# Gates and branch merges of a hybrid encoder block by token, merged state turned to channel rows

## The edit

The eight gate blocks and the eight merges use `by_token` in place of `by_channel`. The merged state then has tokens on its rows, so 32 transposes of 128 by 128 on PE (`turn_merged`, four calls of eight) put it into PSUM with channels on its rows, and ACT and DVE split it from there. Two calls stand inside the last merge, two ahead of chunks 4 and 6 of the first pass of the output projection. The accumulators of the output projection move to banks 4 to 7, those of the routing to banks 0 to 3.

```diff
--- before.py
+++ after.py
@@ -66,7 +66,7 @@
 MIX_FROM, GDN_AGAIN, ATT_FROM = 3, 10, 16
 CONV = ("q", "k", "v")
 TAPS = 5
-TOKEN_MAJOR = ("z", "av")
+TOKEN_MAJOR = ("z", "av", "ga", "gd")
 
 
 LEVELS = 6
@@ -400,7 +400,7 @@
         block_out = sem("block_out")
         gdn_sem = {e: sem(f"gdn_{e}") for e in ("dve", "act", "pool", "pe")}
         att_sem = {e: sem(f"att_{e}") for e in ("dve", "act", "pool", "pe")}
-        merge_dve, merge_pool = sem("merge_dve"), sem("merge_pool")
+        merge_dve, merge_pool, merged_turned = sem("merge_dve"), sem("merge_pool"), sem("merged_turned")
         x_again, out_dve = sem("x_again"), sem("out_dve")
         route_in, turned_read = sem("route_in"), sem("turned_read")
         route_pe, route_dve, route_act = sem("route_pe"), sem("route_dve"), sem("route_act")
@@ -828,6 +828,19 @@
                     att_stage(i, s)
 
 
+            def turn_merged(k):
+
+                pe.wait_ge(merge_pool, k + 1)
+                if k < 2:
+                    pe.wait_ge(merge_dve, 12)
+                else:
+                    pe.wait_ge(m_split_l, 2 * (k - 1))
+                for c in range(4):
+                    for t in range(TT):
+                        last = turn(bank(2 - 2 * (k % 2) + c // 2)[:, (c % 2) * T + t * P:(c % 2) * T + t * P + P],
+                                    gate(0, k)[:, 512 * t + c * P:512 * t + c * P + P], ident)
+                last.then_inc(merged_turned, 1)
+
             for k in range(4):
                 b0 = 4 * (k % 2)
                 if k == 0:
@@ -842,16 +855,18 @@
                     for c in range(HEADS):
                         if k == 0:
                             pe.wait_ge(y_split_l, 4 * br + c // 2 + 1)
-                        by_channel(M0 + (2 * k + br) * HEADS + c, b0 + 2 * br, [y[:, c, :] for y in y_part[br]],
-                                   c == 0, c == HEADS - 1)
+                        by_token(M0 + (2 * k + br) * HEADS + c, b0 + 2 * br, [y[:, c, :] for y in y_part[br]],
+                                 c == 0, c == HEADS - 1)
+                        if k == 3 and br and c in (3, 5):
+                            turn_merged((c - 3) // 2)
 
             def turn_sum(k):
 
                 pe.wait_ge(out_dve, 2 * (k + 1))
-                pe.wait_ge(turned_read, k) if k else pe.wait_ge(merge_dve, 16)
+                pe.wait_ge(turned_read, k) if k else pe.wait_ge(m_split_l, 8)
                 for c in range(4):
                     for t in range(TT):
-                        last = turn(bank(4 + c // 2)[:, (c % 2) * T + t * P:(c % 2) * T + t * P + P],
+                        last = turn(bank(c // 2)[:, (c % 2) * T + t * P:(c % 2) * T + t * P + P],
                                     x_sb[:, t, NB * k + c * P:NB * k + c * P + P], ident)
                 last.then_inc(route_pe, 1)
 
@@ -862,18 +877,21 @@
                 for c in range(4 * k, 4 * k + 4):
 
                     g = 64 * (c % 2)
-                    last = mm(bank(6)[g:g + NR, 0:T], w_route[:, c, :], h2T[:, c, :], start=(c < 2), stop=(c >= KC - 2))
+                    last = mm(bank(2)[g:g + NR, 0:T], w_route[:, c, :], h2T[:, c, :], start=(c < 2), stop=(c >= KC - 2))
                 last.then_inc(route_pe, 1)
 
 
-            pe.wait_ge(merge_dve, 12)
             for k in range(4):
-                if k >= 2:
+                if k < 2:
+                    pe.wait_ge(merge_dve, 14 + 2 * k)
+                else:
                     pe.wait_ge(out_dve, 2 * (k - 1))
                 for c in range(KC):
                     if k == 0:
                         pe.wait_ge(m_split_l, c // 2 + 1)
-                    by_token(O0 + KC * k + c, 2 * (k % 2), [h[:, c, :] for h in h_part], c == 0, c == KC - 1)
+                        if c in (4, 6):
+                            turn_merged(c // 2)
+                    by_token(O0 + KC * k + c, 4 + 2 * (k % 2), [h[:, c, :] for h in h_part], c == 0, c == KC - 1)
                     if k and c == 4:
                         turn_sum(k - 1)
                     if k and c == 10:
@@ -883,7 +901,7 @@
 
             pe.wait_ge(route_dve, LG_COPIED)
             for t in range(TT):
-                last = mm(bank(7)[:, NR * t:NR * t + NR], lg_T[:, t * P:(t + 1) * P], twice[:, 0:NR], start=True, stop=True)
+                last = mm(bank(3)[:, NR * t:NR * t + NR], lg_T[:, t * P:(t + 1) * P], twice[:, 0:NR], start=True, stop=True)
             last.then_inc(route_pe, 1)
             pe.wait_ge(route_dve, MASK_READY)
             mm(bank(1)[:, 0:NE], before, m_mask[:, 0, :], start=True, stop=True)
@@ -1184,8 +1202,8 @@
             for k in range(8):
                 if k == 1:
                     feed(O0 + LEAD)
-                act.wait_ge(merge_pool, k // 2 + 1)
-                g = gate(0, k // 2)[:, 512 * (k % 2):512 * (k % 2) + 512].rearrange("p (a n) -> p a n", n=T)
+                act.wait_ge(merged_turned, k // 2 + 1)
+                g = bank(2 - 2 * (k // 2 % 2) + k % 2).rearrange("p (a n) -> p a n", n=T)
                 act_(h_part[0][:, 2 * k:2 * k + 2, :], g, ACT.Copy).then_inc(m_split_h, 1)
 
             rline = Line(act, route_act)
@@ -1621,12 +1639,12 @@
                 dve.wait_ge(chunk_used, O0 + KC * (k + 1))
                 for t in range(TT):
                     y = x_sb[:, t, NB * k:NB * k + NB]
-                    tt_(y, y, bank(2 * (k % 2) + t), ALU.add).then_inc(out_dve, 1)
+                    tt_(y, y, bank(4 + 2 * (k % 2) + t), ALU.add).then_inc(out_dve, 1)
                 if k < 3:
                     feed(O0 + KC * (k + 1) + 5 + LEAD)
 
                 dve.wait_ge(route_pe, 2 * k + 1)
-                tt_(h2T[:, 4 * k:4 * k + 4, :], banks[:, 4:6, :].rearrange("p b (c n) -> p (b c) n", c=2),
+                tt_(h2T[:, 4 * k:4 * k + 4, :], banks[:, 0:2, :].rearrange("p b (c n) -> p (b c) n", c=2),
                     spread(gffn_n[:, 4 * k:4 * k + 4], 4, T), ALU.mult).then_inc(turned_read, 1)
 
 
@@ -1636,7 +1654,7 @@
             rline(V.reciprocal(rstd, rstd))
             dve.wait_ge(route_pe, 8)
             for g in (0, 64):
-                rline(V.tensor_copy(lg_T[g:g + NR, :], bank(6)[g:g + NR, 0:T]))
+                rline(V.tensor_copy(lg_T[g:g + NR, :], bank(2)[g:g + NR, 0:T]))
             assert rline.n == LG_COPIED
 
             def low_part(t, u):
@@ -1647,7 +1665,7 @@
 
             dve.wait_ge(route_pe, 9)
             for t in range(TT):
-                rline(stt_(logits[:, t], bank(7)[:, NR * t:NR * t + NR], rstd[:, t:t + 1], bias_r, ALU.mult, ALU.add))
+                rline(stt_(logits[:, t], bank(3)[:, NR * t:NR * t + NR], rstd[:, t:t + 1], bias_r, ALU.mult, ALU.add))
             glog = logits[:, :, 0:NG]
             BIG = 1024.0
 
```

## The program it belongs to

```python
h = rms_norm(x, g_mix)                       # (256, 2048)
p = h @ w_in                                 # q, k, v, z, decay, beta, attention q/k/v,
                                             # gate_a (2048 columns), gate_d (2048 columns)
y_a = gated_delta_net(...)                   # (256, 1024)
y_d = differential_attention(...)            # (256, 1024)
merged = (jax.nn.sigmoid(gate_a) * (y_a @ w_branch_a)
          + jax.nn.sigmoid(gate_d) * (y_d @ w_branch_d))
x = x + merged @ w_out
x = x + hier_moe(rms_norm(x, g_ffn), ...)    # top-1 group, top-2 experts, 32 experts
return rms_norm(x, g_final)
```

## The kernel as it stood

| | before |
|---|---|
| time, median of 3 (1941.75 to 1947.66) | 1945.83 us |
| span of the profiled execution | 1944.7 us |
| PE busy | 1877.8 us (97%) |
| DVE busy | 777.6 us (40%) |
| ACT busy | 631.7 us (32%) |
| POOL busy | 77.7 us (4%) |
| split of one chunk, ACT high part (L1052) | 630 ns, x480 |
| split of one chunk, DVE low part (L1359) | 720 ns, x480 |
| chain that ended last, by engine | PE 85%, DMA 7%, DVE 5%, ACT 2% |

### Its profile

How to read it: one execution, slowest core, us unless ns; L and a number is a source line. 1 busy time by engine, 2 the same in 40 slices (tenths; PEclk the granted TensorE clock), 3 DMA queues, 4 the chain that set the end, 5 groups by cost and what they waited for, 6 DMA issues and landing times.

```text
span 1944.7 us, 31780 instructions
## 1 busy us (share of the span) xinstructions
PE 1877.8 (97%) x13401; PEld 1267.5 (65%) x13401; DVE 777.6 (40%) x1339; ACT 631.7 (32%) x1003; POOL 77.7 (4%) x52
## 2 busy tenths in 40 slices
PE   7999999999999999999699999999999999999997
PEld 7978998987999999988444344443444434444342
DVE  6865567655557766665501121111211112111112
ACT  4643433533436665454321111111112121121212
POOL 0011020120200000100000000000000000000000
PEclk9999999999999999999699999999999999999999
DMA  6533333333233447664299999999999999999995
GB/s 233 194 123 117 110 110 124 116 130 130 90 130 131 152 152 264 219 259 146 114 374 407 395 425 411 418 415 412 424 412 417 412 415 425 412 407 411 412 424 219
DMA packets 124893, 539.35 MB, mean 277 GB/s; under 512 B 12529, under 2 KB 12795, under 8 KB 107771
## 3 DMA queue, kind: packets, MB, share of 16 engines
q1 hardware_dynamic: 124523, 537.91, 70.8%
q10 hardware_dynamic: 272, 0.01, 0.0%
HBM read 535.80 MB, written 2.10 MB: 277 GB/s over the span
## 4 chain that ended last, share of the span: by engine, by line
PE 85%; DMA 7%; DVE 5%; ACT 2%; issue 1%; POOL 0%; SPq 0%; DVEq 0%; ACTq 0%; POOLq 0%
PE banks L923 20%; PE banks L946 11%; PE banks L587 11%; PE banks L588 10%; PE banks L589 10%; DMA arena<-in_w_exp_gate_dram 6%; PE banks L912 6%; PE banks L958 4%; PE banks L663 3%; PE banks L933 3%; DVE arena L1497 1%; DVE rounded L1359 1%; ACT rounded L1052 1%; ACT arena L1145 1%; PE banks L760 0%
## 5 line engine op out<-in xcount | busy, mean ns | idle before, releaser
L587 PE MATMUL banks<-rounded 128*128 128x256 f32 (+1 forms) x1664 | 514.0, 309 | 8.2 <-DVE rounded L1359 4.6
L588 PE MATMUL banks<-rounded 128*128 128x256 f32 (+1 forms) x1664 | 500.7, 301 | 0.0
L589 PE MATMUL banks<-rounded 128*128 128x256 f32 (+1 forms) x1664 | 500.3, 301 | 0.0
L923 PE MATMUL banks<-arena 128*64 128x512 f32 x2048 | 456.5, 597 | 5.9 <-DMA arena<-in_w_exp_gate_dram 4.0
L1052 ACT ACTIVATE rounded<-arena 128x512 fp32r<-128x512 f32 x480 | 296.7, 630 | 395.7 <-PE banks L589 393.6
L1359 DVE TENSOR_TENSOR rounded<-arena,rounded 128x512 fp32r<-128x512 f32 x480 | 335.4, 720 | 217.7 <-ACT rounded L1052 215.1
L587 PEld LDWEIGHTS banks<-rounded 128*128 128x128 f32 x1664 | 320.1, 192 | 30.1 <-issue 9.6
L923 PEld LDWEIGHTS banks<-arena 128*64 128x64 f32 x2048 | 144.3, 138 | 296.6 <-issue 280.6
L589 PEld LDWEIGHTS banks<-rounded 128*128 128x128 f32 x1664 | 320.2, 192 | 10.6
L588 PEld LDWEIGHTS banks<-rounded 128*128 128x128 f32 x1664 | 320.5, 193 | 9.2
L1755 DVE TENSOR_TENSOR arena<-arena,banks 128x512 f32<-128x512 f32 x128 | 88.0, 688 | 358.8 <-PE banks L958 357.2
(11 more groups left out here) (256 smaller groups left out, 1021.5 us busy)
## 6 DMA issues: line engine op xcount, KB each, us to landing
arena<-in_w_exp_up_dram SPq DMA_DIRECT2D x64, 2048.0 KB, 19.9
arena<-in_w_exp_down_dram SPq DMA_DIRECT2D x64, 2048.0 KB, 12.1
arena<-in_w_exp_gate_dram SPq DMA_DIRECT2D x64, 2048.0 KB, 18.0
arena<-in_w_in_dram SPq DMA_DIRECT2D x88, 1024.0 KB, 4.9
arena<-in_w_out_dram SPq DMA_DIRECT2D x16, 1024.0 KB, 5.2
arena<-in_w_branch_a_dram SPq DMA_DIRECT2D x8, 1024.0 KB, 5.1
arena<-in_w_branch_d_dram SPq DMA_DIRECT2D x8, 1024.0 KB, 5.1
arena<-in_x_dram SPq DMA_DIRECT2D x2, 1024.0 KB, 6.1
```

The costliest lines, as they stand in the source:

```text
L587: mm(out, lh, rh, start=first, stop=False, skip_group_check=True)
L588: mm(out, lh, rl, start=False, stop=False, skip_group_check=True)
L589: return mm(out, ll, rh, start=False, stop=final, skip_group_check=True)
L923: last = mm(bank(2 + m)[64 * g:64 * g + 64, :], xe[:, 8 * u + c, SLOTS * e:SLOTS * e + SLOTS], expert_unit(2 * m + u, 8, FE)[:, c, :], sta ...
```

## Forecast, written ahead of the run

PE was taken to set the time where the change acts. Pace gain, transposes, stall and attention stages summed as 1945.8 - 15 + 3.2 + 1.5 + 1 = 1936.5 us, range 1931 to 1943.5 us.

## Measured

About level: a run takes 0.21% less time than it did.

The kernel after took 1943.62 us in the median of 20 runs (1937.61 to 1947.39), the kernel before in the same comparison 1947.28 us. The ratio is 0.9979, with a 95% interval from 0.997 to 0.9988, so the change brings about 4.1 us (2.3 to 5.8). The medians themselves differ by 3.7 us.

What follows compares the result with a forecast made beforehand.

Steps and rivals of the forecast that it cites:

- 15 us of pace: Gates and merges: 192 chunks moved to 512-column matmuls save 0.08 us each, 15 us in all.
- gates, 128 chunks at 0.08: Gate blocks: 128 chunks at 1.36 us instead of 1.44 us each, a gain of 10 us.
- gates, given back at stages and waits: Gate blocks: some of the faster pace goes to attention stages answering just in time, a loss of 1 us.
- merges, 64 chunks at 0.08: Merges: 64 chunks at 1.36 us instead of 1.44 us each, a gain of 5 us.
- turns and the stall behind the last: Merged state into output projection: 32 transposes cost 3.2 us, and PE stalls about 1.5 us for chunk 7.
- stages of the attention whose answer comes back just in time: Gate blocks: attention stages that take some of PE's faster pace, a loss of 1 us.
- the largest wait's small total, 4.6 us: Mixed stretch, 500 to 960 us: PE's longest-lasting wait, for ACT's attention copy, 4.6 us; PE sets the time.
- 3.2 us for 32 transposes: Turns of the merged state: eight transposes hold PE 0.79 us, so 32 take 3.2 us.
- 1.5 us for a stall: Output projection: chunk 7 ready 2.5 to 3 us after the last turn, PE has 1.4 us of chunk 6.
- The way to a slower kernel that the forecast named: Gates gain nothing beside DVE and ACT chains, turns stall PE 5 us beyond their time: 1949 us; slower, chance 0.06.
- The experts' part: Experts, after the mixed stretch: start earlier by the same amount, since their weight stream follows PE's use of the buffers.

## Review

### Why the direction was right and half of the forecast gain was missing

**The main cause.** The faster form gave 15 us of pace, as forecast, but some 11 us of it were given back where 5.7 us had been allowed: 4.1 us at the attention's and the DeltaNet's stages in the gate blocks, where 1 us had been allowed, 5.55 us to the turns with the stall behind them, where 4.7 us had been allowed, and by estimate 1.7 to 1.9 us, on average, to a TensorE clock that stood at half more often, for which there was no term. The last of these is hardly larger than its own scatter. The terms by stretch, in us:

| | forecast | shown |
|---|---|---|
| gates, 128 chunks at 0.08 | -10.2 | -10.2 (0.16 a pair where nothing interferes) |
| gates, given back at stages and waits | +1.0 | +4.1 |
| merges, 64 chunks at 0.08 | -5.1 | -5.1 |
| turns and the stall behind the last | +4.7 | +5.55 |
| the clock | none | +3.3 in the profile, +1.7 to +1.9 by the mean clocks |

With 3.3 us for the clock and a start of the gates that came 0.56 us late this gives, within 0.1 us, the -1.86 us at the end of the output projection's first pass in the profile; with the mean clocks' 1.7 to 1.9 us it gives -4.0 to -3.7 us, where the ratio says -4.1 us and the medians -3.7 us.

**The pace.** The forecast said that a chunk takes 1.44 us with 256 columns moving and 1.36 us with 512, since the same columns pass and only the start of a matmul is saved. Right: with the merges alone changed, their stretch fell from 93.95 to 88.86 us, 0.08 us for each of 64 chunks. The 0.227 us behind the 1.36 us is a mean over many starts; two neighbouring rows, rounded to 0.01 us, read 0.23. By the Trainium skill's page "TensorE: Matmul & The Clock Gate", section "Wait — 56ns, not 53.3ns?", the step is the columns at 2.4 GHz plus about 2.5 ns. The traces here agree on the first part and not on the second: 120 ns for 256 columns and 227 ns for 512 are 13 to 14 ns over, with a weight load for each matmul.

**The gates.** The step that failed most was the 1 us allowed for the faster pace of the gates going to "stages of the attention whose answer comes back just in time": 4.1 us went, to stages of the attention and of the DeltaNet. With the gates alone changed, the stretch from the first gate to the merges fell from 251.47 to 246.97 us, 4.5 us, where 9.2 had been forecast. In that run one fall of the clock took 1.65 us; with the changed kernel, its waits filled by idle matmuls and the clock full, it was 245.32 us, a gain of 6.15 us. So 4.1 us of the 10.2 us were given back besides the clock.

The rest can be read pair by pair from the starts of the chunks, which come in 64 pairs with at most one stage behind each, in the profiles before and after. In 11 pairs, all with no stage ahead of them, the full 0.16 us arrives. Another 43, nearly all behind a stage, lose 0.045 us of it on average, 1.9 us in all: behind a stage the first pair takes 0.10 us more than its usual pace with the narrow form and 0.13 us with the wide one. One pair holds the fall of the clock. In the last nine nothing arrives, or less than nothing, 2.1 us in all; in eight of them PE waits for another engine in either kernel, and the wait is longer in the kernel after. Two starts of pairs in either kernel show it, before and after:

```profile
490.44 0.37 PE L587 MATMUL banks<-rounded 128*128 128x256 f32 x1
...
495.92 0.39 PE L587 MATMUL banks<-rounded 128*128 128x256 f32 x1
```

```profile
491.00 0.48 PE L587 MATMUL banks<-rounded 128*128 128x512 f32 x1
...
496.48 0.50 PE L587 MATMUL banks<-rounded 128*128 128x512 f32 x1
```

Both pairs, with a stage of the DeltaNet behind them, take 5.48 us: nothing of the 0.16 us arrived. At the longest wait, of the attention's product for ACT's copy, more is lost than the pair in front of it had to give. PE and ACT there, before and after:

```profile
616.45 1.16 PE L805 MATMUL banks<-arena 128*128 128x128 f32 x8 [2.64 <-ACT arena L1148]
615.82 0.58 ACT L1148 ACTIVATE arena<-banks 128x512 f32<-128x512 f32 x1
```

```profile
614.76 1.16 PE L805 MATMUL banks<-arena 128*128 128x128 f32 x8 [3.17 <-ACT arena L1166]
614.13 0.58 ACT L1166 ACTIVATE arena<-banks 128x512 f32<-128x512 f32 x1
```

The copy came 1.69 us earlier in the kernel after. PE had been that far ahead three pairs before (600.45 against 598.76 us) and 2.11 us ahead at the start of this pair (610.69 against 608.58 us), so the wait took back 0.42 us that the pairs before it had gained, beside this pair's own 0.16 us. The steps of ACT and DVE between took the same time in both kernels. Two more waits for that copy took back 0.15 us each in the same way.

The forecast took the largest wait's small total, 4.6 us, as a sign that PE sets the time all through. But wherever PE waits at all, its own speed buys nothing, and a wait can take back what was gained ahead of it. That the stages and waits are what takes the 4.1 us is shown by the pairs; no kernel with the stages taken out was run.

**The turns.** The forecast gave 3.2 us for 32 transposes and 1.5 us for a stall. Without the turns the kernel took 1936.46 us, and the merges and the first pass of the output projection were 5.55 us shorter. The mechanism was right: ACT and DVE first split the merged state behind the last turn and only then made chunk 7. With that chunk made first, 1.99 us came back. The stall was forecast 0.5 us too small: from the end of the last turn to PE's start on chunk 7 it took 3.35 us (840.19 to 843.54 us) where 2.5 to 3 us had been allowed, and the forecast had left out DVE's own two low parts of the merged state, 1.29 us, which with a short step behind them kept DVE from the chunk until 842.70 us. Each of the four calls of eight transposes cost some 0.1 us more than its 0.79 us, since the first chunk behind it takes that much longer.

**The clock.** The forecast had no term for it. In the profile after, the granted clock was at 1.2 GHz in two stretches of 3.4 us, each costing about 1.65 us: 512 columns took 0.427 us instead of 0.227 us. Ahead of each PE had stood idle 2 us. With those waits filled by idle matmuls of the right length, both falls were gone and the gates and merges together took 335.94 us instead of 339.24 us; the whole kernel took 1939.81 us, ratio 0.996. The Trainium skill's page "TensorE: Matmul & The Clock Gate", section "What's actually happening", says that the half rate is the default and activity lifts it. By that rule the fills should hold the clock, and they did: the mean clock was 0.9864 in the 9 runs, and 0.9873 in 12 runs with longer fills, where the kernel after had 0.9843.

That the change makes such falls likelier is less sure. A wait does not always bring one: the waits were nearly as long in the profile before, with no fall in this part. Nor does a fall in the gates need the wide form: with only the merges changed there was one behind the attention's wait that ended at 614 us, the same wait behind which the clock fell in two of the profiles with the gates by token (and another at 481 us, ahead of the gates). But the fall at the start of the merges stood in all four profiles whose gates went by token and whose waits were not filled, and in neither of the two whose gates went by channel. Over many runs the mean clock was 0.9843 with the change and 0.9851 and 0.9853 before (20, 29 and 20 runs). By estimate that is 1.7 to 1.9 us of time, and by the scatter of these means anything from nothing to 4 us. At an equal mean clock the change brings more: the runs at 0.984 took 1948.6 us before and 1943.9 us after, those at 0.987 (only two after) 1943.6 and 1938.4 us, about 5 us either time. Whether and why the wide form tips the clock is open.

**The way to a slower kernel that the forecast named.** In it the gates gain nothing, which loses 10 us, and the turns stall PE by 5 us beyond their own time, for 1949 us. Of the first 4.1 us were real, of the second 2 us, so it did not add up to a slower kernel. The experts' part moved with the rest, as forecast: 1.86 us earlier at the end of the output projection's first pass and 2.0 us at the end of the span.

### What to carry to other kernels

A faster form of an instruction is worth what each one saves times its count only where that engine runs without waits; go through the interleaved stretches piece by piece, strike the gain from every piece in which the engine waits at all, and ask of each wait whether what ends it moves with the engine or takes back the gain of the pieces ahead too. Put the work that the next product needs ahead of work that waits for a late result. Here a wait of TensorE of 2 us was followed in some profiles by a fall of the clock that cost 1.65 us more, so look at the granted clock of short stretches, and over several runs, before a difference of a few us is put down to code.

### What the runs showed of the hardware

- Matmuls with a weight load each started every 120 ns at 256 columns and every 227 ns at 512: the saving from half as many matmuls is 13 ns for each one dropped.
- Behind a stage of other matmuls the first pair of chunks took 0.10 us more than its pace with 256 columns and 0.13 us more with 512.
- The granted clock of PE fell to its lower level for stretches of 3.4 us, behind waits of 2.0 to 3.2 us, in some profiles and not in others with the same waits; with the waits filled it did not fall there in either of two profiles.
- A matmul of 128 columns of float32 by a 128 by 128 float32 tile took 0.224 us and two records; a filler has to be measured before it fits a wait.
- The 20 runs of the kernel after lie within 10 us of one another, and the clock goes with part of that: 1938.4 us at a mean clock of 0.987 (two runs) and 1944.6 us at 0.983 (three), while the 14 runs at 0.984 alone spread from 1940.79 to 1947.39 us.
